# Attention scores on 64 rows of the array for each key group, in two PSUM banks

### Which function is being tuned?

```python
CHUNK, HEAD_DIM, N_Q_HEADS, N_KV_HEADS = 64, 64, 8, 2     # four query heads for each key head
q = q.reshape(bsz, n_chunks, CHUNK, N_KV_HEADS, GQA_GROUP, HEAD_DIM)
k_band = jnp.concatenate([jnp.pad(k, pad)[:, :-1], k], axis=2)   # the chunk before and this one: 128 keys
scores = jnp.einsum("bnqhgd,bnkhd->bnhgqk", q, k_band) * (HEAD_DIM ** -0.5)
...
probs = jax.nn.softmax(jnp.concatenate([scores, sink], axis=-1), axis=-1)[..., :-1]
out = jnp.einsum("bnhgqk,bnkhd->bnqhgd", probs, v_band)
```

### What does the change do?

The scores take only the 64 rows that hold a group's keys and queries, alternate between the groups, and go to one bank for each group; the second bank is `bank_l`, now one tensor with `bank_s`. ScalarE and VectorE read the scores from both banks. In the plan, the adaLN sums that stood in a slot with scores are one slot later, that of chunk 5 is in slot 18, and the quarters of chunk 11 begin at slot 41.

```diff
-    quarters = {4: 1, 5: 10, ... 10: 35, 11: 42, 12: 48, ...
+    quarters = {4: 1, 5: 10, ... 10: 35, 11: 41, 12: 48, ...
...
-        put(ns[-1] + 2, "as", c)
+        n = ns[-1] + 2
+        put(18 if c == 5 else n + (SLABS[n][0] == "uv"), "as", c)
...
-        bank_t, bank_s, bank_l = psum("bank_t"), psum("bank_s"), psum("bank_l")
+        bank_t = psum("bank_t")
+        bank_sl = ctx.enter_context(nc.psum_tensor("bank_sl", [P, 2, T], F32))
+        bank_s, bank_l = bank_sl[:, 0, :], bank_sl[:, 1, :]
...
-        scores_view = bank_s[:].rearrange("p (i n) -> p i n", n=P)
+        scores_view = bank_sl[:, :, 0:2 * P].rearrange("p g (r n) -> p g r n", n=P)
...
-                take("s", att_exp, (QT + 1) * (NCH * mi + i + 1) - 1)
-                for g in (0, 1):
-                    for pr in (0, 1):
-                        qq = q[mi][:, i, 2 * pr:2 * pr + 2, :].rearrange("p j t -> p (j t)")
-                        ins = pe.matmul(scores_view[:, 2 * g + pr, :], qq, kz[:, g, i * CHUNK:i * CHUNK + P],
+                for bank in "sl":
+                    take(bank, att_exp, (QT + 1) * (NCH * mi + i + 1) - 1)
+                for pr in (0, 1):
+                    for g in (0, 1):
+                        h = slice(g * HEAD, (g + 1) * HEAD)
+                        qq = q[mi][h, i, 2 * pr:2 * pr + 2, :].rearrange("p j t -> p (j t)")
+                        ins = pe.matmul(scores_view[:, g, pr, :], qq, kz[h, g, i * CHUNK:i * CHUNK + P],
                                         start=True, stop=True)
...
-                    act.activation(probs[:, r, p, :], scores_view[:, p, :], ACT.Exp, bias=st[:, r, 1, p:p + 1],
+                    act.activation(probs[:, r, p, :], scores_view[:, p // 2, p % 2, :], ACT.Exp, bias=st[:, r, 1, p:p + 1],
...
-                    dve.memset(s[:, :, 0:CHUNK], NEG).then_inc(att_mask, 1)
+                    dve.memset(s[:, :, :, 0:CHUNK], NEG).then_inc(att_mask, 1)
...
-                dve.tensor_reduce(st[:, r, 0, :], s, AX.X, ALU.max).then_inc(att_max, 1)
+                dve.tensor_reduce(st[:, r, 0, :].rearrange("p (g r) -> p g r", r=2), s, AX.X, ALU.max).then_inc(att_max, 1)
```

More of the change, by code:

```diff
@@ L258, in x_norm @@
                 put(n, "xl", xi, k - 1)
-    quarters = {4: 1, 5: 10, 6: 14, 7: 18, 8: (22, 24, 25, 26), 9: 27, 10: 35, 11: 42, 12: 48, 13: 56, 14: 60, 15: 80,
+    quarters = {4: 1, 5: 10, 6: 14, 7: 18, 8: (22, 24, 25, 26), 9: 27, 10: 35, 11: 41, 12: 48, 13: 56, 14: 60, 15: 80,
                 16: 106, 17: 124, 18: 128, 19: 140, 20: 144, 21: 154, 22: 158, 23: 204}
```

### Where does the old version spend its time?

How to read it: one execution, slowest core, us unless ns; L and a number is a source line. 1 busy time by engine, 2 the same in 40 slices (tenths; PEclk the granted TensorE clock), 3 DMA queues, 4 the chain that set the end, 5 groups by cost and what they waited for, 6 DMA issues and landing times.

```text
span 2150.2 us, 27091 instructions
## 1 busy us (share of the span) xinstructions
PE 2096.9 (98%) x9499; PEld 1707.4 (79%) x9499; DVE 1175.8 (55%) x1902; ACT 1033.0 (48%) x1868; POOL 1400.3 (65%) x1765
## 2 busy tenths in 40 slices
PE   6999999999999999999999999999999999999996
PEld 5787778787888788888788888888778888888885
DVE  5698878676414454877532545587651444333224
ACT  3575356554525675364633656235552464333332
POOL 5987767766668887875557885564546776545452
PEclk9999999999999999999999999999999999999998
DMA  7544544533434354553233332332323232434332
GB/s 266 171 128 148 156 122 143 153 108 98 128 108 126 99 155 134 149 159 97 74 94 108 106 109 86 103 100 74 94 76 105 85 102 82 125 98 128 89 94 72
DMA packets 422165, 250.05 MB, mean 116 GB/s; under 512 B 49062, under 2 KB 393998, under 8 KB 422030
## 3 DMA queue, kind: packets, MB, share of 16 engines
q1 hardware_dynamic: 421162, 248.03, 38.7%
q10 hardware_dynamic: 867, 0.29, 0.1%
HBM read 242.71 MB, written 4.26 MB: 115 GB/s over the span
## 4 chain that ended last, share of the span: by engine, by line
PE 86%; DVE 4%; POOL 4%; ACT 3%; issue 2%; DMA 1%; SPq 1%; DVEq 0%; ACTq 0%; POOLq 0%
PE fg L801 27%; PE fg L803 27%; PE fg L802 27%; POOL w_lo L1706 2%; PE bank_s L879 1%; DVE bank_c L1377 1%; DVE ada_acc L1422 1%; ACT ada L1171 1%; PE bank_t L901 1%; DMA stage_in<-in_x_dram 1%; PE bank_t L888 1%; PE bank_l L818 1%; POOL ssum L1833 0%; PE bank_l L911 0%; PE bank_l L813 0%
## 5 line engine op out<-in xcount | busy, mean ns | idle before, releaser
L1706 POOL TENSOR_TENSOR w_lo<-raw,w_hi 128x256 fp32r<-128x256 f32 (+1 forms) x1440 | 1039.5, 753 | 679.6 <-ACT w_hi L1021 678.8
L801 PE MATMUL fg<-u_hi,w_hi 128*128 128x512 f32 x2112 | 843.6, 399 | 9.9 <-POOL u_lo L1782 3.8
L803 PE MATMUL fg<-u_hi,w_lo 128*128 128x512 f32 x2112 | 825.9, 391 | 0.0
L802 PE MATMUL fg<-u_lo,w_hi 128*128 128x512 f32 x2112 | 825.4, 391 | 0.0
L1021 ACT ACTIVATE w_hi<-raw 128x1024 fp32r<-128x1024 f32 (+2 forms) x392 | 379.4, 968 | 422.8 <-PE fg L803 350.1
L801 PEld LDWEIGHTS fg<-u_hi,w_hi 128*128 128x128 f32 x2112 | 398.5, 189 | 108.6 <-issue 20.6
L802 PEld LDWEIGHTS fg<-u_lo,w_hi 128*128 128x128 f32 x2112 | 398.7, 189 | 85.3 <-issue 5.3
L803 PEld LDWEIGHTS fg<-u_hi,w_lo 128*128 128x128 f32 x2112 | 398.3, 189 | 85.1
L1628 DVE SCALAR_TENSOR_TENSOR x<-fg,mod,x 128x512 f32<-128x512 f32 x160 | 120.0, 750 | 352.8 <-PE fg L803 352.7
L1377 DVE SCALAR_TENSOR_TENSOR bank_c<-glu,par,bank_c 128x512 f32<-128x512 f32 x448 | 305.8, 748 | 0.1
L801 PE MATMUL fg<-h_hi,w_hi 128*128 128x512 f32 x704 | 279.5, 397 | 0.0
(11 more groups left out here) (234 smaller groups left out, 1770.4 us busy)
## 6 DMA issues: line engine op xcount, KB each, us to landing
raw<-in_w_up_dram SPq DMA_DIRECT2D x176, 512.0 KB, 3.8
ada<-in_w_ada_ffn_dram SPq DMA_DIRECT2D x48, 512.0 KB, 4.6
raw<-in_w_down_dram SPq DMA_DIRECT2D x64, 384.0 KB, 3.4
raw<-in_w_in_dram SPq DMA_DIRECT2D x40, 512.0 KB, 3.9
raw<-in_w_down_dram SPq DMA_DIRECT2D x64, 320.0 KB, 3.1
ada<-in_w_ada_mix_dram SPq DMA_DIRECT2D x32, 512.0 KB, 4.6
raw<-in_w_in_dram SPq DMA_DIRECT2D x32, 256.0 KB, 3.8
raw<-in_w_out_dram SPq DMA_DIRECT2D x32, 256.0 KB, 2.9
```

The lines of the kernel that those rows point to most:

```text
L801: pe.matmul(out[:], hi[:, k, :], rhi, start=k == order[0], stop=False)
L802: pe.matmul(out[:], hi[:, k, :], rlo, start=False, stop=False)
L803: ins = pe.matmul(out[:], lo[:, k, :], rhi, start=False, stop=k == order[-1])
L1706: ins = pool.tensor_tensor(w_lo[n % NRAW][:, ks, :], raw[n % NRAW][:, ks, :], w_hi[n % NHI][:, ks, :].bitcast(F32), ALU.subtract)
```

### What were the times without the change?

| | before |
|---|---|
| time, median of 3 (lowest to highest) | 2153.27 us (2151.63 to 2157.24) |
| the profiled execution: its time, its span | 2152.03 us, 2150.2 us |
| TensorE matmul busy | 2096.9 us (98%) |
| TensorE weight load busy | 1707.4 us (79%) |
| VectorE, ScalarE, GpSimd busy | 1175.8, 1033.0, 1400.3 us |
| granted TensorE clock, mean | 0.993 |
| scores, matmul busy | 34.4 us, 256 records |
| chain that ended last, TensorE's share | 86% |

### What was expected?

TensorE, busy 98% of the span, was taken to bound the kernel. Pairing the scores' matmuls would save 8 us, less 5 us of new waits: 3 us saved, so 2150.3 us, range 2142 to 2159.

### Faster or slower?

Change in run time: +0.80%.

The changed kernel took 2170.51 us (median of 4 runs, 2167.02 to 2171.96) against 2152.45 us (4 runs, 2151.31 to 2157.24): a ratio of 1.0080, 95% interval 1.0068 to 1.0092. It is 18 us slower.

The account below looks back on a forecast made before the run.

Parts of the forecast that it names:

- What bounds it: Whole kernel: TensorE bounds it, busy 98% of the span, with nearly all of the chain of waits on it.
- The pairing of two 64-row groups: Scores' matmuls, 32 chunks: two key groups run at once, saving 0.25 us a chunk, 8 us; complete pairing would give 14.
- pairing gives a third and not half: Taken from V's weighting: four records take 0.59 us from start to next start, against 0.88 one after another.
- The weighting of V: Nearest case used to size the pairing: two groups on 64 columns each, four records of 256 columns, 0.59 us.
- The waits for the shared bank: Norm sums' bank: 2.3 us in the third mixer, 2.0 in the last, about 0.8 at VectorE's scratch; together 5 us.
- The adaLN sums only change slots.: adaLN sums in the plan: moved to other slots, with no wait counted for them.
- The strongest way to be slower: Scores: weight loads stay in sequence, nothing overlaps, plus row-use switching and waits: 2161 us; slower by over 0.3%, chance 0.15.
- Its second part: Scores, in the slower case: switching between 64-row and 128-row use costs 0.1 us a chunk.

### Why was the prediction wrong?

The prediction was 2150.3 us (2142 to 2159), 8 us saved less 5 us of new waits. The kernel took 2170.5. The main cause is that the scores' second bank is the bank of the norm and adaLN sums, so TensorE stands still until the exponentials have been taken out of it, and the clock is halved behind such stops: about 10.5 us of new waits and about 9 us of clock, against 3 us saved. With the sums moved clear of the scores in the plan, and all else left as changed, the kernel took 2153.2 us, 0.9 above its own measurement of the kernel before.

- What bounds it. TensorE was said to bound the kernel, and it does: what idled it came out in the time.
- The pairing of two 64-row groups, 0.25 us a chunk, 8 us. The distance from the scores to the transposes fell by just that, from 0.89 to 0.65 us, but partly by luck. The prediction took it that pairing gives a third and not half. The pairs overlap completely (the two records of a pair start 0.007 us apart, and a pair takes 0.11 us like a single record with full rows), which is worth 0.44 us; the delays at the edges take 0.34 us of it back. And I measured only between two starts and left out what lies outside them: the scores start 0.09 us later after the slab and the slab resumes 0.06 us later. Net 0.09 us a chunk, 3 us. With the sums moved clear of the scores, going back to all 128 rows made 2.6 us more work at full clock, which bears it out. The term was mis-sized by 5 us. The weighting of V, from which I took the size, had its own late start in the same timeline (it starts at 1577.23; the slab's last matmul starts at 1576.92, so 1577.15 was due after 0.23 us), and I didn't put it in.
- The waits for the shared bank, 5 us. They were named rightly in three places: 2.62 us measured for 2.3 in the third mixer, 3.86 less 1.44 that was there before, so 2.4, for 2.0 in the last, 0.9 for 0.8 at VectorE's scratch. Left out were 3.4 us at two adaLN sums and 1.0 us behind VectorE's centring. All new waits come to about 10.5 us. The term was half of what it had to be.
- The step that failed in reading: "The adaLN sums only change slots." Two of them went from the place ahead of a chunk's scores in a slot to the place one slot behind them, with one down-projection slab of about 3.5 us between, and the Exps weren't over by then: waits of 2.04 and 1.36 us. Before, such a sum stood ahead of the scores and had its own bank free. With the new slots alone, and the scores in their one bank as before, the kernel took 2153.6 us, ratio 1.0002, so the slots cost nothing by themselves.
- The clock was not in the sum at all, and it is the largest missing term. The waits of 2.04, 1.36, 2.62 and 3.86 us came with 3.4, 3.4, 6.8 and 6.8 us at half clock in the profiled execution, of which TensorE worked 17.7 us; that cost 8.9. With the same waits filled by matmuls that nothing reads, the kernel took 2161.5 us, 9.0 less, the clock back at its level of before: half of the loss.
- The strongest way to be slower that I named, weight loads in sequence with no overlap, with 2161, isn't what happened. The pairs did overlap, their loads too. Its second part, 0.1 us a chunk for changing the row use, did come, and larger (0.34), inside the smaller saving. The kernel is slower by a mechanism that I had priced without its tail.

The sum as it should have been, in us: 2152.5 - 3 (pairing) + 10.5 (waits for the bank) + 9 (clock) = 2169; the 1.5 us left to 2170.5 are of the size of the small new idle stretches elsewhere (1.6 us), which were not followed further.

### What carries over to other kernels?

When a step takes a second bank, list every other user of that bank and price the new waits in both directions, and look at each step that is moved for what now stands directly ahead of it. On a kernel whose TensorE never rests, count a new stop at up to twice its length: four stops of 9.9 us together cost 9 us more in half clock here. That is an average, and a single stop may go free. Measure what a packed matmul saves from the last plain matmul ahead of it to the first one behind it, not between its own first and last, and look at the starts of the single records for what the edges cost. More 64-row matmuls in one go would have more gain to set against the same edges; no run here tried it.

### What did the runs show of the hardware that I had not expected?

- Single stops of 1.4 to 3.9 us of TensorE, in a stream that was busy on both sides, brought the granted clock from 2.4 to 1.2 GHz for 3.4 or 6.8 us; with the stops filled it stayed at 2.4. In the stop of 3.86 us it fell 1.9 us in, in that of 2.62 us 1.8 us in, and behind the two shorter ones 0.8 to 1.0 us after TensorE had resumed. Not each stop of this length does it: the kernel before has one of 1.86 us and one of 2.03 us, and in its profiled execution neither was followed by half clock. With full rows in the two banks, the same stop of 1.86 us was, and stops of 1.25 and 2.52 us were not.
- 64-row float32 matmuls of two row groups do overlap, with their weight loads, and completely: pairs of 128 columns start 0.11 us apart, as single records do with 128 rows. Eight records take 0.65 us for 0.89.
- Going from 128 rows to 64 and back came with 0.34 us of delays a chunk, three quarters of the 0.44 us that four pairs save; a net 0.09 us.
